# Unread identity products in the differential steps of the token attention

### What is the reference?

```python
def diff_attend(q, k, v, lam, scale):          # q, k: two maps m of 32 columns per head
    s = einsum('bhmqd,bhmkd->bhmqk', q, k) * scale      # keys: 512 tokens and 256 context
    p = softmax(s, axis=-1)
    w = p[:, :, 0] - lam * p[:, :, 1]
    return einsum('bhqk,bhkd->bhqd', w, v)

mod_x = silu(c) @ w_ada[l] + b_ada[l]          # 1024 x 6144 weights, each layer
mod_c = silu(c_ctx) @ w_ada[l] + b_ada[l]
```

### What was edited?

At the end of each differential step of the token attention TensorE now waits until the bank of the next transposes is free, and then writes unread identity products into it: three from step 36 on, two in odd steps before that, none in even steps. They read 128x128 and 128x512 constants. `wide` is true for the token attention alone in the first block, and `mix` isn't None for differential steps alone.

```diff
--- before.py
+++ after.py
@@ -1088,8 +1088,11 @@
                 for signal in before:
                     pe.wait_ge(*signal)
 
+                banks_used = []
+
                 def bank_free(b):
 
+                    banks_used.append(b)
                     if b >= 2:
                         pe.wait_ge(*at(att["users"][b - 2], (S, b - 2)))
 
@@ -1201,6 +1204,11 @@
                                               r[:, 2 * t + lane:2 * t + lane + 1].broadcast_to([P, 64]), IDENT,
                                               start=True, stop=True)
                         m.then_inc(*mark("sub_spread", (S, o)))
+                    if att["wide"] and i < len(steps) and steps[i]["mix"] is not None:
+                        b = banks_used[-1] + 1 if banks_used else 0
+                        if b >= 2:
+                            pe.wait_ge(*at(att["users"][b - 2], (S, b - 2)))
+                        keep_busy(3 if i >= ADA_LAST else 2 if i % 2 else 0, turn_bank(b))
 
             def ffn(S, cs, T, groups, parts, normed, ln=None, before_last=None):
                 up = 0
```

### What did one profiled run look like?

The page is one execution under the profiler, slowest core; times in us unless marked ns, Lnnn a source line. Parts: engine busy times, 40 slices in busy tenths (PEclk is TensorE's granted clock), DMA queues, the critical chain, the costliest instruction groups (busy, mean ns, idle before and its releaser), DMA issues.

```text
span 3659.7 us, 50085 instructions
## 1 busy us (share of the span) xinstructions
PE 3528.0 (96%) x19796; PEld 2799.3 (76%) x19796; DVE 1755.0 (48%) x2922; ACT 1524.8 (42%) x2557; POOL 1458.4 (40%) x986
## 2 busy tenths in 40 slices
PE   7999889999999999899999989999999989999998
PEld 5776567888899766578887768878887768888886
DVE  5766645423334766633542776161114686162114
ACT  4445554433455446534332355443223355443222
POOL 4520014444588510034444435344444444434442
PEclk8999999999999999999999999999999999999999
DMA  7613513333365411423333213223333213323331
GB/s 230 161 48 115 174 35 93 93 98 96 105 185 173 114 45 42 155 87 101 93 98 96 76 34 104 81 73 95 97 94 81 75 41 87 98 61 101 93 98 58
DMA packets 642466, 355.59 MB, mean 97 GB/s; under 512 B 70469, under 2 KB 614841, under 8 KB 642233
## 3 DMA queue, kind: packets, MB, share of 16 engines
q1 hardware_dynamic: 630379, 339.66, 32.2%
q10 hardware_dynamic: 11854, 12.72, 1.1%
HBM read 346.28 MB, written 6.05 MB: 96 GB/s over the span
## 4 chain that ended last, share of the span: by engine, by line
PE 89%; DVE 5%; ACT 3%; issue 2%; DMA 1%; POOL 1%; SPq 0%; ACTq 0%; DVEq 0%
PE psum L876 67%; PE psum L1105 5%; PE psum L1136 3%; PE psum L1156 2%; PE psum L900 1%; DVE neg_max L2013 1%; PE psum L1077 1%; ACT work L1574 1%; PE psum L980 1%; PE psum L904 1%; PE psum L1185 1%; PE psum L1036 1%; PE psum L931 1%; PE psum L1163 1%; PE psum L1015 1%
## 5 line engine op out<-in xcount | busy, mean ns | idle before, releaser
L859 POOL TENSOR_TENSOR w_lo<-w_raw,w_hi 128x256 fp32r<-128x256 f32 (+3 forms) x936 | 1396.5, 1512 | 2126.3 <-ACT w_hi L1413 2126.0
L876 PE MATMUL psum<-h_hi,w_hi 128*128 128x512 f32 (+1 forms) x2736 | 1034.2, 378 | 2.5 <-POOL w_lo L859 1.5
L876 PE MATMUL psum<-h_lo,w_hi 128*128 128x512 f32 (+1 forms) x2736 | 1010.1, 369 | 0.0
L876 PE MATMUL psum<-h_hi,w_lo 128*128 128x512 f32 (+1 forms) x2736 | 1010.1, 369 | 0.0
L1413 ACT ACTIVATE w_hi<-w_raw 128x1024 fp32r<-128x1024 f32 (+1 forms) x546 | 570.9, 1047 | 622.5 <-PE psum L876 587.6
L876 PEld LDWEIGHTS psum<-h_hi,w_hi 128*128 128x128 f32 x2736 | 516.5, 189 | 112.0 <-issue 19.8
L876 PEld LDWEIGHTS psum<-h_lo,w_hi 128*128 128x128 f32 x2736 | 516.5, 189 | 94.7 <-issue 9.9
L876 PEld LDWEIGHTS psum<-h_hi,w_lo 128*128 128x128 f32 x2736 | 516.2, 189 | 87.4
L876 PE MATMUL psum<-hid_hi,w_hi 128*128 128x512 f32 (+1 forms) x1040 | 393.0, 378 | 1.8 <-POOL w_lo L859 1.7
L876 PE MATMUL psum<-hid_lo,w_hi 128*128 128x512 f32 (+1 forms) x1040 | 391.8, 377 | 0.0
L876 PE MATMUL psum<-hid_hi,w_lo 128*128 128x512 f32 (+1 forms) x1040 | 391.8, 377 | 0.0
(11 more groups left out here) (248 smaller groups left out, 4280.1 us busy)
## 6 DMA issues: line engine op xcount, KB each, us to landing
w_raw<-in_w_up_dram SPq DMA_DIRECT2D x132, 512.0 KB, 3.8
w_raw<-in_w_ff_dram SPq DMA_DIRECT2D x128, 512.0 KB, 3.8
w_raw<-in_w_in_dram SPq DMA_DIRECT2D x92, 512.0 KB, 3.9
w_raw<-in_w_ada_dram SPq DMA_DIRECT2D x80, 512.0 KB, 4.2
w_raw<-in_w_down_dram SPq DMA_DIRECT2D x48, 512.0 KB, 3.6
w_raw<-in_w_mkv_dram SPq DMA_DIRECT2D x32, 512.0 KB, 3.9
w_raw<-in_w_down_dram SPq DMA_DIRECT2D x24, 384.0 KB, 3.1
w_ada_first<-in_w_ada_dram SPq DMA_DIRECT2D x4, 2048.0 KB, 18.0
```

The source lines that it names most:

```text
L859: m = nc.gpsimd.tensor_tensor(WL[:, c % NSPLIT, k:k + step, :], RAW[:, c % NRAW, k:k + step, :], WH[:, c % NSPLIT, k:k + step, :].bitcast( ...
L876: m = pe.matmul(out_ap, lhs(a, k), rhs(b, k), start=(k == 0 and n == 0), stop=(k == nk - 1 and n == 2))
```

### How long did it take before?

| | |
|---|---|
| time, median of 3 runs | 3668.91 us (3664.64 to 3668.93) |
| profiled execution | 3661.56 us, its span 3659.7 us |
| TensorE busy | 3528.0 us (96%) |
| VectorE / ScalarE / GpSimd busy | 1755.0 / 1524.8 / 1458.4 us |
| mean granted TensorE clock | 0.985 |
| chain that ended last | TensorE 89%, VectorE 5%, ScalarE 3% |

### What was expected?

TensorE was taken to mostly set the pace in the sixteen differential steps. Products showing 7.9 us a layer, 15.8 for both, less 5 us from the clock, gave about +11 us: 3680 us, range 3669 to 3689.

### Did it help?

Change in run time: +0.44%.

| | before | after |
|---|---|---|
| time, median | 3668.92 us | 3684.93 us |
| ratio, with its 95% interval | | 1.0044 (1.0026 to 1.0061) |
| profiled execution, its span | 3661.56, 3659.7 us | 3688.39, 3686.6 us |
| TensorE busy | 3528.0 us | 3572.5 us |
| records of L923 | 90 | 186 |

The kernel is slower by 0.44%, 16 us. The spans of the two profiled executions are further apart than that, 26.9 us, for the execution of before lies 7.4 us under the median of its kernel and that of after 3.5 us over its own. What follows therefore reads steps against steps, and takes the totals of the kernel from the medians and ratios alone.

The account below looks back on a forecast made before the run.

Parts of the forecast that it names:

- A product costs its time less the gap behind it: Differential steps of the token attention: added products show only beyond TensorE's gaps, 0.59 us behind odd steps, 1.55, 0.65, 2.32 in the last four.
- The size of one, 0.85 us: Each unread product is two records; four records last 1.88 us, so 0.85 us each was taken, 20.5 us a layer for 24.
- The terms of the last four steps: Behind the last four steps, three products each (2.56 us) were to show 2.56, 1.0, 1.9 and 0.3 us, 5.8 us a layer.
- The weight wait: Even steps wait up to 0.9 us for a modulation weight; shrinking it leaves 0.2 us for five odd steps, 1.1 for the last.
- The sum per layer: Token attention: what shows of the added products is 7.9 us a layer, 15.8 for both, before the clock.
- The clock gives 5 us back: Fuller steps should hold TensorE's clock, granted at 0.66 around 1545 us; 5 us back over both layers, mostly in the second.
- forecast +11: Whole kernel: the cost shown in both layers, 15.8 us, against 5 us back from the clock, about +11 us.
- The strongest way to the other side: Filler saves 3.4 us in each of five low-clock stretches; 17 us would cancel the cost, time 3668 us.

### Why was the prediction right?

3680 us was forecast, in 3669 to 3689, and 3684.93 us measured. **The main cause is TensorE time that no gap hides, and it lies in the last four steps.** Three unread products occupy TensorE for 2.6 us there, and the gaps give back only part of it. With the three products behind each of the last four steps alone, no others, the kernel took 3684.86 us, ratio 1.0042 (1.0025 to 1.0059), as much as with all of them (1.0044). With those behind the odd steps alone it took 3672.03 us, ratio 1.0013 (1.0001 to 1.0024), and with no product but the added waits for the bank, which stand in all these kernels, 3672.12 us. So 24 products in the last steps cost 12.7 us, and 24 in the odd steps nothing that can be told. The direction and the mechanism were right; that the sum came within 5 us is in part luck, for two of its terms were off and one gap was missing.

- *A product costs its time less the gap behind it.* Right. Three products behind steps 37 and 39 of the attention, where TensorE had 1.55 and 2.32 us to wait, gave a ratio of 1.0002 (0.9992 to 1.0012); the same number behind steps 36 and 38, which had no gap and one of 0.65 us, gave 1.0020 (1.0012 to 1.0029).
- *The size of one, 0.85 us.* Right (24 of them are 20.4 us a layer, where the prediction has 20.5): behind three products the next scores start 2.77 us after the first of them, behind two 1.91 us after it, so one more costs 0.86 us. The Trainium skill, page "FP8 and Floating Point Precision", section "TensorE Precision Notes", says that a product in true FP32 goes four times through the array. From that, four times 512 columns at 2.4 GHz would be 0.85 us, an estimate by the page, and the trace agrees with its 0.86 us.
- *The terms of the last four steps, 2.56, 1.0, 1.9 and 0.3 us.* The first three are right. Between the kernel with these products alone and the one with the waits alone they are 2.71, 1.06 and 1.89 us in the first layer and 2.71, 1.04 and 1.96 in the second. The last is -0.54 in both: a gain. Against the profiled execution of before the whole change shows 2.68, 1.14, 1.51 and -0.24 in the first layer, where before lost 0.8 us of its own at a lower clock in step 38 (5.40 us to the next scores, 4.64 in the second layer).
- *The weight wait gives back most of an odd step's cost: 0.2 us each for five, 1.1 for the sixth.* Right in kind, wrong in size, and right in the sum by luck. In the first layer the scores of step 33 start 2.30 us later, after four odd steps, so 0.6 us is left of each and not 0.2: the even steps give back 0.76, 0.05, 0.56 and 0.85 us. The 0.76 is not a weight wait either; it was one of 0.94 us for ScalarE's copy of the modulation rows. That step 35 nevertheless starts only 1.21 us later in both layers, against 1.0 forecast, is the work of step 34, with a gap of 1.39 us for ScalarE's `rstd` that the prediction doesn't have: filled from step 33, this step got 2.36 and 3.82 us shorter. Step 36 starts a further 1.26 us later. That there is a weight wait which products can fill was shown with the same products put ahead of the modulation products, so that the buffer is freed later: the wait grows (5.9 us in four waits in the first layer, 1.9 before) and the kernel took 3681.75 us, not 3672.03.
- *The sum per layer, 7.9 us, 15.8 in both, before the clock.* From the scores of step 25 to the last TensorE work of the attention the first layer takes 98.42 us and took 90.86 in the profiled executions, 7.56 us more, and the second 9.65 us more. Together that is 17.2 us, with the clock's part in it.
- *The clock gives 5 us back.* The step from fuller steps to a better clock held for the whole change: the mean grant in the two layers' attention rose from 0.94 and 0.90 to 1.00 and 0.96. It isn't sure for every filler: the profile with the odd steps' products alone has 0.89 and 0.91 there, that with the waits alone 0.91 and 0.91. The size was over-estimated. By an estimate from the starts of the steps, the lower clock that went gave back 1.3 and 2.7 us in step 34 (its shortening less the 1.1 us by which its gap shrank), 0.8 in step 38 of the first layer, and 0.2 and 0.6 behind step 39, 5.6 us in all. But two new stretches in the second layer took 3.3: the values of step 27 took 2.80 instead of 1.53 us, and the three products behind step 36 4.52 instead of 2.84. That leaves 2 us and not 5. (What products behind step 39 bring is an even time: 14.84 or 14.85 us from its scores to the end of the attention in each of the six cases, three kernels and two layers, that have them, and 14.04 to 15.71 us, 15.05 in the mean, in the ten without.) Without the clock the path would then have cost some 19.5 us and not 15.8. These two errors point the same way, and they are what parts the forecast +11 from the 17.2 us of the two layers in the profiles; the interval of the measurement, 10 to 22 us, holds +11 too.
- *The strongest way to the other side, 17 us given back by the clock.* It didn't come about: the same estimate finds 5.6 us given back, and 3.3 taken.
- *The added waits, which the prediction left out.* Alone they gave 3672.12 us, ratio 1.0008 (0.9999 to 1.0017), so -0.4 to 6 us of the 16 may be theirs. How many is open. Counted once, they also let the parts add up: 15 for the last four with the waits and 5 for the odd steps with the waits, less the 3 of the waits, is 17, against 16 for both.

### What carries over to other kernels?

Filler in an in-order engine is free only up to the gaps that follow it, so read the gap of each step in the timeline and size the filler by it; what is over the gap is paid in full (in the last four steps 24 products, 20 us of TensorE, for 12.7 us of time). Read every step, too: here one gap of 1.39 us in one of the sixteen steps, with the lower clock behind it, paid 2.4 and 3.8 us of the filler in the odd ones. Ask of each gap what ends it: one that a buffer's release ends, a step later, can pay for filler put behind the release, and not for the same filler put ahead of it. Count on the clock only for what runs show: here it gave back less than half of what was hoped, since new stretches at the lower clock came elsewhere. And when an edit adds a wait with the filler, measure the wait alone.

### What did the runs show of the hardware?

A stretch at 1.2 GHz can stand in work without a gap. In the second layer of the kernel after TensorE was busy for 10.00 of 10.00 us from 1490 on (by its records, whose ends are modelled), and the one gap shown in the 20 us ahead of it is of 0.43 us (at 1471); yet the granted clock is 0.83 there. The Trainium skill, page "TensorE: Matmul & The Clock Gate", section "What's actually happening", has the clock at 1.2 or 2.4 GHz by how busy TensorE has been recently; both levels are in these traces, and a fall in such full work is more than that sentence would lead one to expect.

Code that is the same in both kernels, 10110 TensorE records from the tenth product behind the second attention to the end, took 7.8 us more in the profiled execution of after (2099.7 to 2091.9 us). Two places that ran at the full clock before had stretches at the lower one there. There are places the other way round as well. Summed over stretches of 20 us, the grant missing to full is 14.8 us before and 22.8 after, which is about the difference in time. Busy time by stretch of the kernel after, at 2170 and 3010 us:

```profile
2170.00:2180.00 10.00, 7.70 (x56) 5.96 (x58) 6.23 (x26) 4.30 (x14) 0.00 (x0) 0.69 0.01 2
...
3010.00:3020.00 10.00, 9.29 (x68) 6.66 (x70) 5.27 (x24) 4.74 (x15) 0.00 (x0) 0.66 0.01 2
```

A single pair of executions of this kernel is thus no measure of a change of some microseconds. A comparison step by step within the part that was changed is one only where the clock is full in both.

Over many executions the grant does follow the filler. Its mean over the whole kernel was 0.982 in 19 and in 23 executions of the kernel before and in 10 with the waits alone. It was 0.985 in 4 executions with all products, 0.983 in 10 with those of the odd steps alone, and 0.985 in 11 with three products behind steps 37 and 39. There 0.003 more grant is some 11 us at the full clock (an estimate), and the time stayed within -3 to 4 us of before: a higher mean grant is not as much time won. That the filler itself uses part of it, and that other parts lie off the path, would fit, but no run parts the two.
